# A hybrid attention and RWKV step: cached latents loaded in blocks and turned by VectorE

## The chip, the cores and the metric

The kernel runs on one core of one Trainium2 chip. The metric is device microseconds of one execution, taken as the median of several runs; a profiled execution gives the trace.

## What is computed

The reference is one inference step of a one-layer decoder, for a prompt of 512 positions and for 8 sample sequences of 4 new positions each. A combined projection feeds a latent attention with 8 heads (group A) and an RWKV-7 recurrence with 8 heads (group B); both are gated, projected and added to the residual, and a gated per-layer embedding is added. All is float32. The part that this change is mostly about is the attention of the samples over 4096 cached positions each, 32 pages of 128 positions, found through a page table. A page holds 256 latent numbers and 32 rotary ones for each position:

```python
def step(carry, phys):
    c_blk = cache_ckv[layer, phys]
    kp_blk = cache_kpe[layer, phys]
    kn_blk, v_blk = _decompress(c_blk, w_ukv, g_kn)
    return _merge(carry, _attn_partial(qn, qp, kn_blk, kp_blk, v_blk, None)), None
```

`_decompress` multiplies the latents by `w_ukv` and normalises each head's keys by their root mean square; `_attn_partial` gives scores, their softmax and the weighted sum.

## The kernel before, in words

**Pages.** The 8 x 32 pages are taken in 64 groups of four, `u` = 0 to 63, and each group in four slots `t` = 0 to 3. For a group SyncE (SP) reads four page numbers from SBUF into registers (`page_numbers`, L416), issues four loads of 128 KB each into `c_ring` (`latent_pages`, L422; page `x` goes to partitions 32x to 32x+31, four positions a partition, 1 KB each) and four loads of 16 KB into `r_ring` (L437). The ring has four places; SP waits until the weighted sum of the group four back has read its place (`vv_ps`, L431 to L432).

TensorE turns the latents so that latent numbers lie on partitions: for each half `k` of the 256 numbers four transposes (`turn_c`, L455) into one PSUM bank, which VectorE (k = 0, L618) and ScalarE (k = 1, L543) copy to `c_T`. The two halves share the bank, so the second waits for the copy of the first. In each slot `norms` (L500) multiplies 128 positions of `c_T` by `wk`, 512 wide; ScalarE squares the result (L554) and VectorE sums it by heads (L627). `turn_r` (L464) turns the rotary part in slot 2, `dots` (L468, L472) makes the products with the queries in slot 3, VectorE copies them out (L622), multiplies in the scales, adds, and takes the maximum. One group later ScalarE makes the weights, two groups later TensorE turns them (L484) and makes the weighted sum `values` (L489) from `c_ring`, which VectorE merges (L660).

**Order.** Each engine's page work is a generator, and a `Stream` runs it beside the other work: `on_pe.go(n)` in another stage's code gives the next n slots. Each engine thus has one fixed order of page slots and other work. The other work comes in stages: the input projection and its preparation (`for p in range(RWC)`), with no pages until its end; the prompt's recurrence in chunks; the samples' recurrence; the prompt's latents; the prompt's attention (L2559 to L2577); and a tail. After each stage stands `recycle()`, a barrier of all engines (L207). What is left of the pages runs alone, then the tail runs without pages. SP issues the loads of a stage on the same queue as the pages, in the order of its program.

**Other lines.** In the prompt's attention a second product (L2560) adds the causal mask to the scores in PSUM. At the start SP loads four tiles of the prompt's rows (L718), then the first weights (L725). The matrix `wk` is copied by ScalarE out of `wukv`, the latent weights. L290 is the helper that issues every store. L1145 and L647 are elementwise operations of VectorE, L1289 the first transposes of the input rows.

## Time and profile before

| | |
|---|---|
| median of 3 runs | 1370.22 us (1369.78 to 1373.98) |
| profiled execution | 1373.91 us |
| its span, first to last instruction | 1372.0 us |
| TensorE busy | 1301.0 us (95%) |
| VectorE, ScalarE, GpSimd busy | 707.8, 459.9 and 150.8 us |
| TensorE's mean granted clock | 0.973 of full |

Instructions are named by their line in the kernel. Busy time leaves out waiting, register work and the issuing of DMAs, so SP has no busy time on the page; what its queue does is read from its order of time (SPq stands for a sequencer's instruction).

### The profile page before, as it was taken

What the parts mean: (1) busy time and instruction counts of PE and PEld (TensorE: products, weight loads), DVE (VectorE), ACT (ScalarE), POOL (GpSimd) and SP (SyncE); (2) the same over time, 40 slices, a digit from 0 to 9 for tenths busy, and PEclk for the clock granted to TensorE, in tenths of its full rate; (3) what the DMA queues carried; (4) which work ended last, traced back from release to release, by engine and by line L of the source; (5) the groups of instructions that cost most, each with busy time, mean ns of one, the idle gap of its engine ahead of it and who ended that gap; (6) DMA issues with size and microseconds to landing.
All of it is one profiled execution on the core that took longest, in us unless ns stands there. A gap on an engine that the chain in (4) does not pass through costs nothing. (4 is left out here: it accounts for less than half of the span.)

```text
span 1372.0 us, 26075 instructions
## 1 busy us (share of the span) xinstructions
PE 1301.0 (95%) x9543; PEld 750.1 (55%) x9543; DVE 707.8 (52%) x1749; ACT 459.9 (34%) x1108; POOL 150.8 (11%) x182
## 2 busy tenths in 40 slices
PE   5999999699999999999989999999999999989898
PEld 3545677556666666555445445666544444445343
DVE  3001436644665656555737876667666666520321
ACT  3001343233343433332434433434344444310220
POOL 0000314400020201114402230000000000000000
PEclk9999999789999999999999999999999999998999
DMA  5422121101111111131141113221334221101000
GB/s 206 155 74 54 32 62 32 52 19 37 37 37 37 37 37 37 37 71 36 40 129 41 40 39 113 97 90 43 86 112 116 68 69 53 49 0 35 16 16 35
DMA packets 82995, 81.49 MB, mean 59 GB/s; under 512 B 18946, under 2 KB 76611, under 8 KB 82868
## 3 DMA queue, kind: packets, MB, share of 16 engines
q1 hardware_dynamic: 80452, 73.87, 18.1%
q10 hardware_dynamic: 2416, 5.96, 1.2%
q8 instruction: 76, 1.25, 0.4%
q14 instruction: 51, 0.42, 0.1%
HBM read 75.72 MB, written 4.07 MB: 58 GB/s over the span
## 5 line engine op out<-in xcount | busy, mean ns | idle before, releaser
L500 PE MATMUL PS<-wk,c_T 128*128 128x512 f32 x1024 | 500.8, 612 | 0.0
L627 DVE TENSOR_REDUCE ssq<-sq__69 128x8 f32<-128x512 f32 x256 | 175.4, 685 | 221.1 <-ACT sq__69 L554 218.7
L500 PEld LDWEIGHTS PS<-wk,c_T 128*128 128x128 f32 x1024 | 176.3, 192 | 163.0 <-issue 145.7
L554 ACT ACTIVATE sq__69<-PS 128x512 f32<-128x512 f32 x256 | 152.8, 597 | 320.5 <-PE PS L500 320.2
L455 PE MATMUL PS<-cst,c_ring 128*128 128x128 f32 x512 | 83.0, 287 | 24.7 <-DVE c_ring L663 10.1
L1470 PE MATMUL PS<-xnT,w_ring 128*128 128x276 f32 x416 | 104.7, 409 | 0.0
L455 PEld LDWEIGHTS PS<-cst,c_ring 128*128 128x128 f32 x512 | 60.4, 147 | 69.7 <-issue 45.0
L1304 PE MATMUL PS<-w_ring,xnT 128*128 128x424 f32 x256 | 95.3, 530 | 2.1 <-DMA w_ring<-in_w_in 2.1
L1470 PEld LDWEIGHTS PS<-xnT,w_ring 128*128 128x128 f32 x416 | 79.9, 195 | 21.9 <-issue 4.1
L1304 PEld LDWEIGHTS PS<-w_ring,xnT 128*128 128x128 f32 x256 | 48.5, 193 | 46.8 <-issue 44.3
L2655 PE MATMUL PS<-w_g,nT 128*128 128x512 f32 x128 | 56.0, 594 | 0.0
L618 DVE COPY c_T<-PS 128x512 f32<-128x512 f32 x64 | 43.7, 683 | 16.8 <-PE PS L455 16.6
L977 DVE COPY nat<-PS 128x424 f32<-128x424 f32 x8 | 4.8, 598 | 78.1 <-PE PS L1304 78.1
L543 ACT COPY c_T<-PS 128x512 f32<-128x512 f32 x64 | 37.3, 582 | 23.1 <-PE PS L455 23.0
L489 PE MATMUL PS<-c_ring,ew 128*32 128x257 f32 x512 | 41.2, 393 | 0.2 <-ACT ew L575 0.2
L472 PE MATMUL PS<-c_T,qp 128*32 128x128 f32 x1024 | 41.2, 279 | 0.0
L2655 PEld LDWEIGHTS PS<-w_g,nT 128*128 128x128 f32 x128 | 24.1, 190 | 30.9 <-issue 30.9
L2931 ACT ACTIVATE pr<-PS,mx 128x128 f32<-128x128 f32 (+3 forms) x32 | 16.9, 527 | 64.2 <-DVE mx L2781 64.2
L1251 POOL TENSOR_TENSOR diff<-cur 128x512 f32<-128x512 f32 x13 | 17.4, 1338 | 187.0 <-DVE cur_s L1155 176.1
L660 DVE SCALAR_TENSOR_TENSOR acc<-acc,ms,PS 128x257 f32<-128x257 f32 x64 | 30.4, 474 | 12.8 <-PE PS L489 12.8
L2847 DVE TENSOR_TENSOR yo<-PS,sgate 128x1024 f32<-128x1024 f32 (+1 forms) x5 | 5.1, 1012 | 59.5 <-ACT sgate L2963 41.0
L1151 DVE COPY cur<-PS 128x236 f32<-128x236 f32 x13 | 5.2, 400 | 58.8 <-PE PS L1470 51.7
(534 smaller groups left out, 1873.3 us busy)
## 6 DMA issues: line engine op xcount, KB each, us to landing
c_ring<-in_cache_ckv SPq DMA_DIRECT2D x256, 128.0 KB, 2.8
w_ring<-in_w_in SPq DMA_DIRECT2D x4, 1696.0 KB, 14.4
w_ring<-in_w_in SPq DMA_DIRECT2D x9, 512.0 KB, 5.0
r_ring<-in_cache_kpe SPq DMA_DIRECT2D x256, 16.0 KB, 1.8
w_o<-in_w_out SPq DMA_DIRECT2D x8, 512.0 KB, 3.7
w_g<-in_w_ple_gate SPq DMA_DIRECT2D x8, 512.0 KB, 3.6
xn<-in_x_prompt SPq DMA_DIRECT2D x4, 512.0 KB, 7.0
w_ring<-in_w_in SPq DMA_DIRECT2D x2, 1024.0 KB, 5.8
```

The lines of the kernel that those rows point to most:

```text
L455: mm = pe.transpose(PS[:, TURN, t * P:(t + 1) * P], c_ring[:, u % RING, t, k * P:(k + 1) * P], ident)
L472: mm = pe.matmul(PS[t * QH:(t + 1) * QH, TURN, 2 * P:3 * P], qp[:, k, u // STEPS, :], c_T[:, u % 2, k, t * P:(t + 1) * P], start=(k == 0), ...
L489: mm = pe.matmul(PS[t * QH:(t + 1) * QH, MISC, at_v], ew[:, t * QH:(t + 1) * QH], c_ring[:, u % RING, t, :], start=True, stop=True)
L500: mm = pe.matmul(PS[:, NORM[v % 2], :], c_T[:, u % 2, k, t * P:(t + 1) * P], wk[:, k], start=(k == 0), stop=(k == 1))
L543: nc.scalar.copy(c_T[:, u % 2, 1, :], PS[:, TURN, :]).then_inc(k1_sb, 1)
L554: nc.scalar.activation(sq_[:, v % 2, :], PS[:, NORM[v % 2], :], ACT.Square).then_inc(no_sb, 1)
L618: dve.tensor_copy(c_T[:, u % 2, 0, :], PS[:, TURN, :]).then_inc(k0_sb, 1)
L627: dve.tensor_reduce(ssq[:, u % 2, t * H:(t + 1) * H], sq_[:, v % 2, :].rearrange("p (h c) -> p h c", h=H), AX.X, ALU.add).then_inc(red_sb, 1)
L660: dve.scalar_tensor_tensor(out=acc[:, b, :], in0=acc[:, b, :], scalar=ms[:, 3:4], in1=PS[:, MISC, at_v], op0=ALU.mult, op1=ALU.add).then_i ...
L1304: mm = pe.matmul(PS[:, u % 4, 0:w], xnT[:, k, i * P:(i + 1) * P], w_ring[:, c % 2, k, 0:w], start=(k == 0), stop=(k == KD - 1))
L1470: mm = pe.matmul(PS[:, 2 * (p % 2) + part, 0:t1 - t0], w_ring[:, wc % 2, k, at_:at_ + P], xnT[:, k, t0:t1], start=(k == 0), stop=(k == KD ...
L2655: mm = pe.matmul(PS[:, g_bank(i) + half, :], nT[:, i % 2, k, :], w_g[:, k, half * 512:(half + 1) * 512], start=(k == 0), stop=(k == KD - 1))
```

## The change

- The latents are loaded twice. `latent_pages` stays, for the weighted sums, with a ring of two places in place of four. `latent_blocks` loads them a second time into `c_blocks`: each page in four DMAs, one for each block of 64 latent numbers, 32 partitions x 4 positions x 256 bytes. They run three groups ahead, so that the page numbers of a group are read a second time.
- VectorE turns them: two `transpose` instructions a group, each a grid of 32 x 32 blocks, write `c_T` from SBUF. The 512 transposes of TensorE and their copies out of PSUM go. `wk` has its rows in the order of the blocks and is loaded from HBM in eight DMAs on SP's queue; ScalarE's copy goes.
- In the slots of a group `turn_r` moves from slot 2 to slot 0 and `dots` from slot 3 to slot 1, ahead of `values`. Copying the dots moves from VectorE to ScalarE.
- The chunks, the samples' recurrence and the prompt's latents become functions that run in one block, without the two barriers between them.
- The causal mask is added by VectorE in PSUM before the maximum, and the second product goes.
- At the start the first weights are loaded behind the first tile of rows, and the first projections and the preparation's terms are put in another order on each engine (left out below).

```diff
 NSTEP = BS * STEPS
-RING = 4
+RING = 2
+R_RING = 4
 QH = H * TS
 NORM, TURN, MISC = (0, 1), 2, 3
 CHUNK_SLOTS = (NT - 1) * 17
-SEQ_SLOTS = 23
+SEQ_SLOTS = 24
...
         assert place.at <= w_ring_at
         pages_at = place.at = w_ring_at
+        c_blocks = place("c_blocks", [P, RING, GT, GT, KVL // 4])
...
-        ahead_pages = 3
+        blocks_ahead, pages_ahead = 2, 1
 
...
+        def latent_blocks(u, page):
+            for x in range(GT):
+                rows_x = io["cache_ckv"][bass.ds(page[x], 1)].rearrange("o (p t) c -> (o p) t c", t=GT)
+                for g in range(4):
+                    nc.sync.dma_start(c_blocks[32 * g:32 * g + 32, u % RING, :, x, :],
+                                      rows_x[:, :, g * (KVL // 4):(g + 1) * (KVL // 4)]).then_inc(b_in[u % RING], 16)
+
+        def rope_pages(u, page):
+            for x in range(GT):
+                p4 = slice(32 * x, 32 * x + 32)
+                nc.sync.dma_start(r_ring[p4, u % R_RING, :],
+                                  io["cache_kpe"][bass.ds(page[x], 1)].rearrange("o (p t) c -> (o p) (t c)", t=GT)
+                                  ).then_inc(r_in[u % R_RING], 16)
+
         def pages_sp():
             sp = nc.sync
+            for u in range(blocks_ahead):
+                rope_pages(u, page_numbers(u))
+            for u in range(pages_ahead, RING):
+                latent_pages(u, page_numbers(u))
+            sp.wait_ge(ct_sb, 1)
+            page = page_numbers(RING)
+            latent_blocks(RING, page)
+            rope_pages(RING, page)
+            yield
             for u in range(NSTEP):
-                page = page_numbers(u)
                 if u >= RING:
+                    page = page_numbers(u)
                     sp.wait_ge(vv_ps, u - RING + 1)
                     sp.sem_inc(slot_taken, 1)
-                if u >= ahead_pages:
                     latent_pages(u, page)
-                for x in range(GT):
-                    p4 = slice(32 * x, 32 * x + 32)
-                    sp.dma_start(r_ring[p4, u % RING, :],
-                                 io["cache_kpe"][bass.ds(page[x], 1)].rearrange("o (p t) c -> (o p) (t c)", t=GT)
-                                 ).then_inc(r_in[u % RING], 16)
+                v = u + RING + 1
+                if v < NSTEP:
+                    page = page_numbers(v)
+                    sp.wait_ge(ct_sb, v - RING + 1)
+                    sp.sem_inc(slot_taken, 1)
+                    latent_blocks(v, page)
+                    if v >= R_RING:
+                        sp.wait_ge(tn_ps, v - R_RING + 1)
+                    rope_pages(v, page)
                 yield
 
         def pages_pe():
             pe = nc.tensor
 
-            def turn_c(u, k):
-                if k == 0:
-                    pe.wait_ge(c_in[u % RING], 16 * GT * (u // RING + 1))
-                    if u == 1:
-                        pe.wait_ge(k1_sb, 1)
-                    if u >= 2:
-                        pe.wait_ge(rp_sb, u - 1)
-                else:
-                    pe.wait_ge(k0_sb, u + 1)
-                for t in range(GT):
-                    mm = pe.transpose(PS[:, TURN, t * P:(t + 1) * P], c_ring[:, u % RING, t, k * P:(k + 1) * P], ident)
-                mm.then_inc((k0_ps, k1_ps)[k], 1)
-
             def turn_r(u):
-                pe.wait_ge(r_in[u % RING], 16 * GT * (u // RING + 1))
-                if u + 1 < NSTEP:
-                    pe.wait_ge(k1_sb, u + 2)
-                else:
+                pe.wait_ge(r_in[u % R_RING], 16 * GT * (u // R_RING + 1))
+                if u >= 1:
                     pe.wait_ge(rp_sb, u)
-                pe.transpose(PS[:, TURN, 0:P], r_ring[:, u % RING, :], ident).then_inc(tn_ps, 1)
+                pe.transpose(PS[:, TURN, 0:P], r_ring[:, u % R_RING, :], ident).then_inc(tn_ps, 1)
 
             def dots(u):
+                pe.wait_ge(ct_sb, u + 1)
                 pe.wait_ge(tn_sb, u + 1)
                 pe.matmul(PS[:, TURN, P:2 * P], q_rope[:, u // STEPS].rearrange("p x q -> p (x q)"), r_T[:],
...
 
             def values(u):
+                if u == 0:
+                    pe.wait_ge(ring_ready, 1)
+                pe.wait_ge(c_in[u % RING], 16 * GT * (u // RING + 1))
                 pe.wait_ge(ew_sb, u + 1)
                 for t in range(GT):
...
 
-            pe.wait_ge(ring_ready, 1)
-            turn_c(0, 0)
-            turn_c(0, 1)
+            yield
+            yield
             for u, t in slots:
-                ahead = u + 1 < NSTEP
                 if t == 0:
-                    if ahead:
-                        turn_c(u + 1, 0)
+                    turn_r(u)
                     if u >= 2:
                         turn_weights(u - 2)
                 if t == 1:
-                    if ahead:
-                        turn_c(u + 1, 1)
+                    dots(u)
                     if u >= 2:
                         values(u - 2)
-                if t == 2:
-                    turn_r(u)
-                    if u >= 1:
-                        turn_scale(u - 1)
-                if t == 3:
-                    dots(u)
+                if t == 2 and u >= 1:
+                    turn_scale(u - 1)
                 norms(u, t)
                 yield
...
+
+            def dotted(u):
+                if u >= 1:
+                    act.wait_ge(top_sb, u)
...
                 nc.scalar.copy(ew[:], PS[:, MISC, at_t]).then_inc(ew_sb, 1)
 
-            turned_c(0)
+            yield
+            yield
             for u, t in slots:
-                ahead = u + 1 < NSTEP
                 if t == 0:
+                    turned_r(u)
                     if u >= 2:
                         turned_weights(u - 2)
                     if u >= 1:
                         roots(u - 1)
-                    square(u, t)
-                if t == 1:
-                    if ahead:
-                        turned_c(u + 1)
-                    square(u, t)
-                if t == 2:
-                    turned_r(u)
-                    square(u, t)
                 if t == 3:
                     if u >= 1:
                         weights(u - 1)
-                    square(u, t)
+                    dotted(u)
+                square(u, t)
                 yield
...
 
             def turned_c(u):
-                dve.wait_ge(k0_ps, u + 1)
-                dve.tensor_copy(c_T[:, u % 2, 0, :], PS[:, TURN, :]).then_inc(k0_sb, 1)
-
-            def dotted(u):
-                dve.wait_ge(rp_ps, u + 1)
-                dve.tensor_copy(dots_s[:].rearrange("p x c -> p (x c)"), PS[:, TURN, P:3 * P]).then_inc(rp_sb, 1)
+                dve.wait_ge(b_in[u % RING], 16 * GT * 4 * (u // RING + 1))
+                if u >= 2:
+                    dve.wait_ge(rp_ps, u - 1)
+                    dve.wait_ge(no_ps, (u - 1) * GT)
+                parts_c = c_blocks[:, u % RING].rearrange("p t x (k c) -> p k (t x) c", k=2)
+                dve.transpose(c_T[:, u % 2, 0, :].rearrange("p (b q) -> p b q", q=32), parts_c[:, 0])
+                dve.transpose(c_T[:, u % 2, 1, :].rearrange("p (b q) -> p b q", q=32), parts_c[:, 1]).then_inc(ct_sb, 1)
 
             def reduce(u, t):
...
             dve.memset(c_ring[:, :, :, KVL:KVL + 1], 1.0).then_inc(ring_ready, 1)
-            turned_c(0)
+            yield
             for u, t in slots:
                 ahead = u + 1 < NSTEP
                 if t == 0:
@@ -673,8 +682,6 @@
                     merge(u - 2)
                 if t == 2 and u >= 1:
                     score(u - 1)
-                if t == 3:
-                    dotted(u)
                 reduce(u, t)
                 yield
...
 
         whole_slots = len(slots) + 1
-        on_sp = Stream(pages_sp(), lambda slot: min(NSTEP, max(RING, (slot - 2) // GT + RING - 1)))
+        on_sp = Stream(pages_sp(), lambda slot: min(NSTEP + 1, slot // GT + 1))
...
+                for i in range(1, NT - 1):
+                    tile_in(i)
+                sp.dma_start(xn[0:NS, NT - 1, :], io["x_sample"]).then_inc(x_in[NT - 1], 16)
+                sp.dma_start(stx[:], io["state_shift"]).then_inc(x_in[NT], 16)
                 weights(1)
                 sp.wait_ge(xn_ready, NT)
...
+                        for g in range(4):
+                            for k in range(2):
+                                c0 = g * (KVL // 4) + 32 * k
+                                nope = io["w_ukv"][c0:c0 + 32, :].rearrange("i (h c) -> i h c", h=H)[:, :, 0:NOPE]
+                                sp.dma_start(wk[32 * g:32 * g + 32, k].rearrange("p (h c) -> p h c", h=H), nope
+                                             ).then_inc(wk_in, 16)
                     if n == 5:
                         sp.wait_ge(xT_ps, NT + 1)
...
                 sp.wait_ge(rw_ps, sum(c <= len(chunks) - 2 for c in chunk_of))
-                for u in range(ahead_pages):
-                    latent_pages(u, page_numbers(u))
+                for u in range(blocks_ahead):
+                    page = page_numbers(u)
+                    latent_blocks(u, page)
+                    if u < pages_ahead:
+                        latent_pages(u, page)
                 sp.wait_ge(rw_ps, RWC)
...
+        def chunk_sp(sp):
...
+                chunk_sp(sp)
+                seqs_sp(sp)
+                lat_sp(sp)
...
-        recycle()
...
                         pe.wait_ge(pr_sb, u - 1)
-                    pe.matmul(bank(u % 2)[:, 0:w], qT[:, h, i * P:(i + 1) * P], k_T[:, h, 0:w], start=True, stop=False)
-                    pe.matmul(bank(u % 2)[:, w - P:w], ident, con("causal"), start=False, stop=True).then_inc(sc_ps, 1)
+                    pe.matmul(bank(u % 2)[:, 0:w], qT[:, h, i * P:(i + 1) * P], k_T[:, h, 0:w], start=True, stop=True
+                              ).then_inc(sc_ps, 1)
...
                     dve.wait_ge(sc_ps, u + 1)
+                    V(dve.tensor_tensor(bank(u % 2)[:, w - P:w], bank(u % 2)[:, w - P:w], con("causal"), ALU.add))
                     dve.tensor_reduce(mx[:, u % 2, 0:1], bank(u % 2)[:, 0:w], AX.X, ALU.max, negate=True).then_inc(mx_sb, 1)
 
```

## Rows read from the trace of the kernel before

**Rows 1.** The page's busy time of each engine, share of the span, instructions.
```profile
span 1372.0 us, 26075 instructions
PE 1301.0 (95%) x9543; PEld 750.1 (55%) x9543; DVE 707.8 (52%) x1749; ACT 459.9 (34%) x1108; POOL 150.8 (11%) x182
```
**Rows 2.** Stretches: length, busy us of PE, PEld, DVE, ACT, POOL; clock; DMA; GB/s.
```profile
240.00:275.00 35.00, 23.33 (x98) 18.24 (x99) 24.10 (x37) 8.41 (x15) 17.15 (x13) 0.76 0.17 51
...
0.00:275.00 275.00, 246.86 (x1024) 158.56 (x1025) 96.38 (x207) 69.62 (x132) 54.17 (x61) 0.96 0.26 83
275.00:965.00 690.00, 662.10 (x6765) 402.01 (x6764) 427.05 (x1073) 265.64 (x672) 96.67 (x121) 0.98 0.18 52
965.00:1191.00 226.00, 226.00 (x1214) 111.53 (x1213) 140.81 (x392) 96.05 (x251) 0.00 (x0) 1.00 0.27 79
1191.00:1372.00 181.00, 166.06 (x545) 77.97 (x543) 43.53 (x79) 28.58 (x53) 0.00 (x0) 0.94 0.07 25
```
**Rows 3.** Chain of waits in order of time: start us, us, what; a group's first product.
```profile
849.90 1.92 PE PS L500 x4
...
865.99 1.92 PE PS L500 x4
...
968.34 1.91 PE PS L500 x4
...
978.20 1.91 PE PS L500 x4
```
**Rows 4.** SP's queue in order of time, pages alone: start us, us, instruction, count.
```profile
998.17 2.83 SPq L422 DMA_DIRECT2D c_ring<-in_cache_ckv  x4
1001.19 2.20 SPq L437 DMA_DIRECT2D r_ring<-in_cache_kpe  x4
...
1008.03 2.88 SPq L422 DMA_DIRECT2D c_ring<-in_cache_ckv  x4
1011.09 1.94 SPq L437 DMA_DIRECT2D r_ring<-in_cache_kpe  x4
```
**Rows 5.** SP's own waits: who waited for whom, us in total, times, longest.
```profile
SPq L432 <- PE PS L489: 330.7, 57, 15.7
...
SPq L738 <- PE PS L1314: 88.1, 4, 25.1
```
**Rows 6.** Groups of instructions by line: busy us, mean ns; idle before, and releaser.
```profile
L455 PE MATMUL PS<-cst,c_ring 128*128 128x128 f32 x512 | 83.0, 287 | 24.7 <-DVE c_ring L663 10.1 <-PEq L207 5.8 <-DVE dots_s L622 4.2
...
L618 DVE COPY c_T<-PS 128x512 f32<-128x512 f32 x64 | 43.7, 683 | 16.8 <-PE PS L455 16.6
...
L622 DVE COPY dots_s<-PS 128x256 f32<-128x256 f32 x64 | 26.7, 416 | 8.7 <-PE PS L472 8.5
...
L647 DVE TENSOR_TENSOR sc<-dots_s,PS 128x128 f32<-128x128 f32 x64 | 17.8, 279 | 13.9 <-PE PS L480 13.6 <-issue 0.2
...
L2560 PE MATMUL PS<-cst 128*128 128x128 f32 x64 | 12.3, 273 | 0.0
...
L1145 DVE TENSOR_TENSOR BT<-BT,ip 128x544 f32<-128x544 f32 x4 | 6.0, 1491 | 0.1
```
**Rows 7.** Single lines on SP's queue: duration ns min/median/max, first and last start.
```profile
L422 SPq DMA_DIRECT2D c_ring<-in_cache_ckv x256: 563/572/1386, 241.3 to 1168.2; - x128
...
L437 SPq DMA_DIRECT2D r_ring<-in_cache_kpe x256: 315/316/1716, 261.9 to 1170.5; - x128
...
L290 SPq DMA_DIRECT2D out_wkv_sample<-s_nat x8: 595/650/685, 676.0 to 690.5; - x8
L290 SPq DMA_DIRECT2D out_wkv_prompt<-wkv_t x1: 699/699/699, 582.2 to 582.2; - x1
```
**Rows 8.** SP's queue in order of time, at the first page loads, merged.
```profile
241.35 14.16 SPq L422 DMA_DIRECT2D c_ring<-in_cache_ckv  x12
```
**Rows 9.** The page's DMA issues: count, KB each, median us to landing.
```profile
c_ring<-in_cache_ckv SPq DMA_DIRECT2D x256, 128.0 KB, 2.8
...
s_nat<-in_state_wkv SPq DMA_DIRECT2D x1, 1024.0 KB, 8.3
```
**Rows 10.** Waits of the engines: us in total, times, longest.
```profile
PE PS L1289 <- DVE xn L962: 12.0, 1, 12.0
...
PE PS L455 <- PEq L207: 5.8, 1, 5.8
```

More of the change, by code:

```diff
@@ L1305, in project @@
                                        start=(k == 0), stop=(k == KD - 1))
+                        if c == 0 and k == KD // 2 - 1:
+                            turn(i + 1)
                     mm.then_inc(nat_ps, 1)
@@ L1328, in _ @@
                 turn(0)
-                turn(1)
-                project(0)
-                turn(2)
-                project(1)
-                turn(3)
-                project(2)
-                turn(4)
-                project(3)
+                for u in range(NM):
+                    project(u)
                 turn(5)
@@ new lines, in chunk_pe @@
+                mm.then_inc(l_ps, 1)
+                for h in range(H):
+                    for ck in HALVES:
+                        mm = pe.matmul(eight(2, ck)[:, at_head(h), :], gram[ck, at_head(h), 2, :],
+                                       vn[ck, i, h * HN:(h + 1) * HN], start=True, stop=True)
+                mm.then_inc(w_ps, 1)
+                on_pe.go(2)
+                pe.wait_ge(low_sb, 3 * i + 1)
+                products(0, gram[:, :, 0], low[:, 0])
+                products(1, low[:, 0], gram[:, :, 0]).then_inc(y2_ps, 1)
@@ new lines, in chunk_pe @@
+                on_pe.go(1)
+                pe.wait_ge(u5_sb, i + 1)
+                pe.wait_ge(low_sb, 3 * i + 3)
+                turns(3, ua)
+                products(0, low[:, 2], ua).then_inc(t5_ps, 1)
+                on_pe.go(1)
+                pe.wait_ge(t5_sb, i + 1)
+                products(1, pa[:, 0], pa[:, 1]).then_inc(u6_ps, 1)
+                on_pe.go(1)
+                pe.wait_ge(u6_sb, i + 1)
+                for o in range(H):
+                    for ck in HALVES:
+                        mm = pe.matmul(bank(2 + o // 4)[ck, (o % 4) * P:(o % 4 + 1) * P], ub[ck, o, :], aw[ck, o, :, :],
+                                       start=True, stop=True)
@@ new lines, in chunk_pe @@
+                mm.then_inc(rt_ps, 1)
+                for h in range(H):
+                    o, j, hs = at_head(h), h // 2, slice(h * HN, (h + 1) * HN)
+                    for c, ck in enumerate(HALVES):
+                        dst = bank(2 + c)[hp(h), j * HN:(j + 1) * HN]
+                        pe.matmul(dst, bk[ck, 1, hs], vn[ck, i, hs], start=True, stop=False)
+                        mm = pe.matmul(dst, bk[ck, 0, hs], nw[ck, o, 1, :], start=False, stop=True)
+                mm.then_inc(h_ps, 1)
@@ new lines, in chunk_pe @@
+                on_pe.go(1)
+                pe.wait_ge(rt_sb, i + 1)
+                pe.wait_ge(s_clear, 1)
+                for h in range(H):
+                    mm = pe.matmul(bank(0)[hp(h), h // 2 * HN:(h // 2 + 1) * HN], gt[hp(h), 0, h // 2, :],
+                                   st[hp(h), 2 * i % 3, h // 2, :], start=True, stop=True)
+                mm.then_inc(s_ps, 1)
+                pe.wait_ge(hc_sb, i + 1)
+                for h in range(H):
+                    o, j, hs = at_head(h), h // 2, slice(h * HN, (h + 1) * HN)
+                    for ck in HALVES:
+                        dst = eight(2, ck)[:, o, :]
+                        pe.matmul(dst, gram[ck, o, 1, :], nw[ck, o, 1, :], start=True, stop=False)
+                        mm = pe.matmul(dst, gram[ck, o, 3, :], vn[ck, i, hs], start=False, stop=True)
@@ new lines, in chunk_pool @@
+        def chunk_pool(pool):
+            a0 = CONST["dn16n"][0]
+            for i in range(NP):
+                pool.wait_ge(lc_sb, i + 1)
+                for x in range(3):
+                    mask = cst[:, a0 + x * HN:a0 + (x + 1) * HN].rearrange("p (o c) -> p o c", o=1).to_broadcast([P, H, HN])
+                    nc.gpsimd.tensor_tensor(low[:, x], raw_l[:], mask, ALU.mult).then_inc(low_sb, 1)
+                if i >= 1:
+                    gated(i - 1)
+            tk = slice(TP, TALL)
+            for x in range(2):
+                nc.gpsimd.tensor_copy(AR_s[:, x], AR[:, :, x, tk])
+            nc.gpsimd.tensor_copy(BT_s[:], BT[:, :, tk])
+            nc.gpsimd.tensor_copy(kT_s[:], kT[:, :, tk])
+            G(nc.gpsimd.tensor_copy(vT_s[:], vT[:, :, tk]))
+            pool.sem_inc(rows_kept, 1)
```

1541 lines of the change are left out of this document (751 added, 790 removed).

## The prediction

> **What bounds the kernel now.** I read four views, the broad ones first. The page gives TensorE 1301.0 of 1372.0 us busy [rows 1]. The stretches show that this is no average over different limits: TensorE is busy 247 of the first 275 us, 662 of the 690 us in which cached pages run beside other work, all 226 us of the pages alone, and 166 of 181 us of the tail [rows 2]. The chain of waits then gives the pace: one group u of four pages takes 978.20 - 968.34 = 9.86 us when alone and 865.99 - 849.90 = 16.09 us beside attention [rows 3]. So TensorE sets the end, and VectorE and ScalarE are covered. The view that decides this change is another one: the queue of SyncE (SP), which issues every page load. In the pages alone it issues four latent loads in 2.83 us, four rotary loads in 2.20 us, and starts the next group 9.86 us after the last one [rows 4]. It has slack, 330.7 us of waiting for a free ring slot in 57 waits [rows 5], but that is only 5.8 us a group.
>
> **The change, part by part.**
>
> *TensorE.* 512 transposes (L455) go, 83.0 us busy, eight a group, 83.0 / 64 = 1.30 us. In attention the 64 mask records (L2560) go, 12.3 us [rows 6]. Both lie on today's path. A group alone then needs 9.86 - 1.30 = 8.56 us of TensorE, beside attention 14.8 us. Putting the products with the queries in front of the weighted sums, with the rotary turn a slot or two earlier, only reorders these records: nothing, if TensorE stays the bound.
>
> *VectorE and ScalarE.* VectorE loses its 683 ns eviction (L618) and the 416 ns copy of the dots (L622), which goes to ScalarE in place of a like eviction there. It gains two transposes of 128x512 in SBUF. The trace shows no such operation. Bounds: nothing, if they run free beside other work; above, the slowest elementwise VectorE row of that width, 1491 ns (L1145) [rows 6]. I take 683 ns, the move of the same 128x512. A group then costs VectorE 2 x 0.683 - 0.683 - 0.416 = +0.27 us, at most +1.9, on 140.8 us busy in 226 us [rows 2]. That fits under 8.56 us a group. The mask's 32 additions on VectorE (279 ns each by L647 [rows 6]) hide behind TensorE's page work there.
>
> The change adds waits here. VectorE's transposes wait for the landing of 16 block loads in slot 0 of each group; behind them in its queue stand the scales of the last group, the sum by heads of this slot and the other stage's work. Through the squares' buffers TensorE's `norms` wait for those sums two slots later, so a late landing stops everything, work without pages too. `values` waits for its own latents and holds up `norms` behind it; those are issued ahead of the blocks and land first. What decides is when blocks land, and that is SP's.
>
> *SP.* This is the dear part. Before, a group costs SP four page-number reads and 8 DMAs. After, its latents are loaded twice: as now, in 4 DMAs, for the weighted sums, and in blocks for the turning, 4 pages x 4 column blocks = 16 DMAs of 32 KB. The page numbers are read twice as well, since blocks run three groups ahead of the other load. Prices, by rows:
> - A latent load holds the queue 572 ns, with address work around it [rows 7]; four take 2.83 us from the first start to the last end [rows 4], so one every (2.83 - 0.57) / 3 = 0.755 us.
> - A rotary load holds it 316 ns [rows 7]; four take 1.94 us [rows 4], 2.1 us with the step to the next.
> - Four page numbers: 12 latent loads with two readings between them take 14.16 us [rows 8]. Without the loads (3 x 2.83) that leaves 2.83 us each, less 0.2 us of address work: 2.6 us.
> - A block load is not in the trace. It has the latent load's shape, 32 partitions x 4 rows and an address from a register, with 256 B runs in place of 1 KB. Below stands the rotary load, one every 0.50 us; above, static stores with 256 B runs at 650 and 699 ns [rows 7], with 0.18 us of address work 0.83 to 0.88. I take 0.755, the row with the same shape: 16 x 0.755 = 12.1 us.
>
> A group then needs 2 x 2.6 + 4 x 0.755 + 12.1 + 2.1 + 0.2 (an estimate for its three waits) = 22.6 us of SP, against 8.56 to 14.8 us of TensorE. SP becomes the bound of every group, and TensorE waits for it. Its slack of 5.8 us a group does not hold what is added, 12.1 + 2.6 = 14.7 us.
>
> Not the transfers: a load of 1 MB in 256 B runs landed after 8.3 us [rows 9], and a group's blocks are half of that, 4.2 us at most. The Trainium skill ("DMA: Bandwidth & Descriptors", Rules for kernel authors) speaks against this part too: it wants many small transfers put together and calls those under 64 KB mostly overhead. The trace agrees for the issue, which costs a 128 KB latent load 0.755 us.
>
> *Moved work.* The first weights load ahead of tiles 1 to 3; TensorE's wait of 12.0 us for the first normalised rows [rows 10] bounds a gain, and tiles that come later a like loss: -12 to +12 us. I take -4. The eight DMAs that fill wk stand on SP ahead of a weight load, at 0.83 us each 7 us; they lie under SP's 88.1 us of waiting there [rows 5]. On VectorE the wait for the first blocks stands in the preparation, with two shifts queued behind it; SP starts page loads at 238.7 us (241.35 less 2.6 [rows 8]), the blocks land 2.6 + 12.1 + 2.8 us later, at 256. The preparation's reordering touches at most the 11.7 us that TensorE idled from 240 to 275 [rows 2]; SP does not wait for it, so I take 0. Two of four barriers go; TensorE waited 5.8 us at one [rows 10], so I count 10 us only where TensorE is the bound.
>
> **The sum**, against the profiled execution of 1373.9 us (span 1372.0), 3.7 us above the median of 1370.2:
> 1. SP starts page loads at 238.7 us.
> 2. Ahead of the steady run: blocks of five groups 60.5, two groups of latents 6.0, five of rotary loads 10.5, eight readings 20.8: 97.8, to 336.5.
> 3. 59 iterations that load both kinds (u = 2 to 60) x 22.6 = 1333, to 1670.
> 4. Some 40 other loads and stores on this queue, at about 0.5 us: 20, to 1690.
> 5. SP waits where it used to have slack: after a barrier the next group's latents wait for a weighted sum one or two slots on, and stores wait for sample work. No row prices this; from 0 to 60 us, I take 25, two or three slots at each of several places: 1715.
> 6. Landing 2.8 us [rows 9], then the last two groups at 8.56: 1735.
> 7. The tail as before, 1372 - 1191 = 181 [rows 2]: 1916. Outside the span +1.9, the front -4: **1914, say 1915 us**, 40% slower.
>
> What TensorE saves is spent in waiting. Its clock will fall too: from 240 to 275 us, busy 23.3 of 35, it was granted 0.76 between its two levels of 1.2 and 2.4 GHz [rows 2]. At 0.76 a group beside attention needs 14.8 / 0.76 = 19.5 us, still below 22.6, so I price it at nothing.
>
> **The rivals.**
> *A. Blocks issue as cheaply as rotary loads*, 0.50 us. For it: half the bytes a row of the rotary load and the same 32 partitions. Against: the latent load differs mainly by its four rows a partition, and blocks have those. 1024 x 0.255 = 261 us less: 1653.
> *B. Blocks are dearer*, like the other 256 B forms, 0.88 us: 1024 x 0.128 = 131 more, 2045. For it: both rows with such runs hold the queue for 595 ns and more. Against: they have 64 partitions and another dimension.
> *C. Issuing is hidden, TensorE stays the bound, and the kernel gets faster.* SP's other work is 10.5 us a group (22.6 - 12.1). Beside attention, with TensorE at 14.8, that leaves 4.3 us for 16 blocks, under 0.27 us each, less than the shortest interval of any row; from there on TensorE decides. Where pages are alone (226 / 9.86 = 23 groups), SP's 10.5 exceeds 8.56 even with blocks at nothing: 23 x 1.9 = 44 us. Then 1373.9 - 83.0 - 12.3 - 10 - 4 + 44 = 1309 us. The Trainium skill ("DMA: Bandwidth & Descriptors", Issuing engines are not separate DMA queues) says what this rival needs: that the sequencer's time to start a DMA is usually small beside the DMA itself. By that rule the sum would be C's. The trace disagrees for these small loads: 0.755 us of SP against 2.8 us to landing [rows 9], with one queue issuing them all.
>
> **How the numbers follow.** Forecast (a block every 0.65 to 0.83 us) 0.72; A 0.13; B 0.10; C 0.05. The range reaches from A without stalls (1630) to the forecast with 0.83 us blocks (+77) and more stalls (2030); C and the upper part of B stay out. Faster by over 0.3%, about what a measurement can tell from no change: 0.05, C alone. Within it: 0.01. Slower: 0.94, since even A is.
>
> **What would show it.** Right: in the changed kernel's SP queue, blocks follow each other every 0.75 us with hardly a wait; a group takes 22 to 23 us everywhere, also in the pages alone; VectorE's longest wait is for the landing of blocks, TensorE's busy share falls to about 1205 / 1915 = 63%, and its granted clock below 0.97. Wrong: SP still waits for ring slots, or a group takes 9 to 10 us when alone. If the interval is another, the time moves by 1024 times the difference. VectorE's transposes over 3 us each would make VectorE matter, which nothing here suggests.

## The result

| | before | after |
|---|---|---|
| median | 1372.1 us (1369.78 to 1374.93, 4 runs) | 1893.22 us (1889.36 to 1894.75, 4 runs) |
| ratio, 95% interval | | 1.379 (1.375 to 1.383) |
| span of the profiled execution | 1372.0 us | 1892.3 us |
| TensorE busy, mean granted clock | 1301.0 us, 0.973 | 1332.3 us, 0.841 |

The page of the kernel after (busy time by engine; then groups by line with busy us, mean ns, idle before and its releaser; last the DMA issues with count, KB each and us to landing):

```profile
span 1892.3 us, 28981 instructions
...
PE 1332.3 (70%) x8967; PEld 739.5 (39%) x8967; DVE 718.0 (38%) x1781; ACT 438.2 (23%) x1107; POOL 150.3 (8%) x182
...
L518 PE MATMUL PS<-wk,c_T 128*128 128x512 f32 x1024 | 577.8, 699 | 0.0
...
L628 DVE STREAM_TRANSPOSE c_T<-c_blocks 128x512 f32<-128x512 f32 x64 | 45.4, 710 | 491.2 <-DMA c_blocks<-in_cache_ckv 491.1
...
L629 DVE STREAM_TRANSPOSE c_T<-c_blocks 128x512 f32<-128x512 f32 x64 | 42.8, 669 | 0.0
...
c_blocks<-in_cache_ckv SPq DMA_DIRECT2D x1024, 32.0 KB, 2.1
```

No engine of the page is near full any more [rows 1]. VectorE turns a group in 1.38 us, but stood 491 us ahead of those turns, waiting for blocks. What sets the pace has no busy time on the page: SP's queue. Its order of time (start us, us, instruction, count) at the first steady group, in the pages alone, and at the end:

```profile
335.52 2.88 SPq L425 DMA_DIRECT2D c_ring<-in_cache_ckv  x4
340.88 12.52 SPq L433 DMA_DIRECT2D c_blocks<-in_cache_ckv  x16
...
1519.99 2.85 SPq L425 DMA_DIRECT2D c_ring<-in_cache_ckv  x4
1525.30 12.19 SPq L433 DMA_DIRECT2D c_blocks<-in_cache_ckv  x16
1537.67 1.94 SPq L439 DMA_DIRECT2D r_ring<-in_cache_kpe  x4
1542.09 2.86 SPq L425 DMA_DIRECT2D c_ring<-in_cache_ckv  x4
...
1697.85 13.85 SPq L425 DMA_DIRECT2D c_ring<-in_cache_ckv  x12
```

From 1519.99 to 1542.09 one group takes 22.1 us: 2.85 of latents, 12.2 of blocks, 1.94 of rotary loads, and two gaps of 2.5 us in which page numbers are read. Against the 9.86 us of [rows 4], nothing but blocks and one more reading has been added, and no gap is left over. SP's waits from 238 to 1695 us, the longest two (who waited for whom: us, times, longest):

```profile
SPq L458 <- PE PS L507: 3.3, 1, 3.3
SPq L208 <- PEq L208: 2.3, 2, 1.3
```

The 330.7 us in which SP waited for a free ring slot [rows 5] are used up. The other engines' waits from 275 to 1713 us show the reverse side:

```profile
ACT sq__69 L566 <- PE PS L518: 708.4, 189, 16.1
DVE c_T L628 <- DMA c_blocks<-in_cache_ckv: 480.7, 52, 13.2
...
PE PS L495 <- DVE acc L667: 337.1, 39, 12.8
```

Everything waits for the landing of blocks, through VectorE's queue, where sums and merges stand behind the turning. The stretches before, in and after attention, and the tail (length, busy us of PE, PEld, DVE, ACT, POOL; clock; DMA share; GB/s):

```profile
275.00:1058.00 783.00, 545.59 (x5699) 317.85 (x5697) 330.10 (x809) 203.56 (x519) 94.19 (x121) 0.82 0.22 55
1058.00:1210.00 152.00, 122.68 (x636) 71.31 (x637) 95.20 (x284) 45.81 (x146) 0.00 (x0) 0.91 0.32 90
...
1470.00:1713.00 243.00, 125.06 (x505) 56.44 (x506) 74.00 (x201) 44.31 (x125) 0.00 (x0) 0.73 0.22 56
1713.00:1893.00 180.00, 164.51 (x546) 77.67 (x544) 43.58 (x80) 28.58 (x53) 0.00 (x0) 0.95 0.07 25
```

All 520 us lie before the tail, which takes as long as before [rows 2]. The DMA engines are busy a fifth to a third of the time, so the data has room on the way. With TensorE busy half of the time, its granted clock falls to 0.73, between its two levels of 1.2 and 2.4 GHz. In the profiled executions of all runs, those below too, it is 0.99 or 1.00 in the first 235 us and 0.94 or 0.95 in the tail, so single runs can be set beside each other.

### The profile page after: what moved, and what is told of

The parts are those of the page before. It is cut to its first block and busy times, and to the rows that moved or that the text cites. A ratio compares the mean times of both kernels' runs of the same rounds, so it can differ in the third digit from the quotient of the medians.

```text
span 1892.3 us, 28981 instructions
## 1 busy us (share of the span) xinstructions
PE 1332.3 (70%) x8967; PEld 739.5 (39%) x8967; DVE 718.0 (38%) x1781; ACT 438.2 (23%) x1107; POOL 150.3 (8%) x182
## 2 busy tenths in 40 slices
DMA packets 232654, 115.83 MB, mean 61 GB/s; under 512 B 168578, under 2 KB 226243, under 8 KB 232500
## 5 line engine op out<-in xcount | busy, mean ns | idle before, releaser
L518 PE MATMUL PS<-wk,c_T 128*128 128x512 f32 x1024 | 577.8, 699 | 0.0
L518 PEld LDWEIGHTS PS<-wk,c_T 128*128 128x128 f32 x1024 | 214.5, 229 | 214.4 <-issue 200.7
L495 PE MATMUL PS<-cst,rep 128*128 128x128 f32 x64 | 25.8, 403 | 337.1 <-DVE acc L667 337.1
L628 DVE STREAM_TRANSPOSE c_T<-c_blocks 128x512 f32<-128x512 f32 x64 | 45.4, 710 | 491.2 <-DMA c_blocks<-in_cache_ckv 491.1
L495 PEld LDWEIGHTS PS<-cst,rep 128*128 128x128 f32 x64 | 11.8, 184 | 364.1 <-issue 363.0
L2607 PE MATMUL PS<-k_Tp,qTp 96*128 96x128 f32 (+3 forms) x64 | 23.7, 453 | 34.4 <-PEq L208 34.4
L2980 ACT ACTIVATE pr<-PS,mx 128x128 f32<-128x128 f32 (+3 forms) x32 | 16.9, 527 | 133.2 <-DVE mx L2830 133.2
L629 DVE STREAM_TRANSPOSE c_T<-c_blocks 128x512 f32<-128x512 f32 x64 | 42.8, 669 | 0.0
L2615 PE MATMUL PS<-cst,pr 128*128 128x128 f32 x80 | 15.9, 299 | 29.5 <-ACT pr L2980 29.5
L2607 PEld LDWEIGHTS PS<-k_Tp,qTp 96*128 96x128 f32 x64 | 13.2, 207 | 52.0 <-issue 50.1
L1839 POOL TENSOR_TENSOR low<-raw_l,cst 128x512 f32<-128x512 f32 x12 | 12.7, 1089 | 254.6 <-ACT raw_l L1794 254.6
## 6 DMA issues: line engine op xcount, KB each, us to landing
xn<-in_x_prompt SPq DMA_DIRECT2D x4, 512.0 KB, 10.7
```

Source lines behind the costliest of these rows:

```text
L495: pe.transpose(PS[:, MISC, at_t], rep[:], ident).then_inc(scale_ps, 1)
L518: mm = pe.matmul(PS[:, NORM[v % 2], :], c_T[:, u % 2, k, t * P:(t + 1) * P], wk[:, k], start=(k == 0), stop=(k == 1))
L628: dve.transpose(c_T[:, u % 2, 0, :].rearrange("p (b q) -> p b q", q=32), parts_c[:, 0])
L629: dve.transpose(c_T[:, u % 2, 1, :].rearrange("p (b q) -> p b q", q=32), parts_c[:, 1]).then_inc(ct_sb, 1)
```

## The experiments

My theory: SP's issuing, 0.75 us for each latent load whatever its bytes and some 2.4 us for each set of page numbers, sets the pace of every group. Rivals: the transfers (bytes, or packets of 256 bytes), VectorE's turning, and the joined stages with the other small parts. Times from one run each unless a ratio stands with them; the kernel before took 1374 to 1378 us in the median beside them.

**The rest of the change, without the second loading**

```diff
-RING = 2
-R_RING = 4
+RING = 4
...
-        def latent_blocks(u, page):
...
+            def turn_c(u, k):
...
-                                c0 = g * (KVL // 4) + 32 * k
+                                c0 = k * P + 32 * g
```

> The change without its first part: pages are loaded once and turned by TensorE in the order of the kernel before; the mask on VectorE, the joined stages, the loads of the weights and the preparation's order stay as changed. Theory, SP's issuing of the second load costs everything: nothing of the slowdown is left, and the forecast's small terms decide, 12.3 us of mask records, 10 of barriers and 4 of the front less than before: about 1346 us, 0.98 of before; 1335 to 1372 would fit. Rival, the joined stages or the mask's additions stop TensorE and make up a good part of the 521 us: over 1500 us.

Measured: 1352.19 us, ratio 0.982 (0.981 to 0.984): faster than both kernels, than the one before by 1.8%. The whole loss belongs to the second loading and what goes with it. The forecast size, 1346, was close, but not from the terms that I gave it, as these lines show: the key products of the pages (`norms`), then the score products of attention (x count: ns min/median/max, first to last start). Before:

```profile
L500 PE MATMUL PS<-wk,c_T x1024: 592/592/1061, 274.3 to 1190.4; 128*128 128x512 f32 x171
...
L2559 PE MATMUL PS<-k_Tp,qTp x64: 272/432/595, 833.2 to 956.6; 96*128 96x128 f32 x16, 96*128 96x256 f32 x16, 96*128 96x384 f32 x16, 96*128 96x512 f32 x16
```

and this kernel:

```profile
L500 PE MATMUL PS<-wk,c_T x1024: 592/592/1223, 260.5 to 1173.0; 128*128 128x512 f32 x171
...
L2603 PE MATMUL PS<-k_Tp,qTp x64: 272/483/634, 819.8 to 940.9; 96*128 96x128 f32 x16, 96*128 96x256 f32 x16, 96*128 96x384 f32 x16, 96*128 96x512 f32 x16
```

Pages start 13.8 us earlier (274.3 to 260.5): that is the front and the preparation's order, which I had put at 4 and 0. From there to attention it takes 559.3 us and took 558.9, but with one more slot of page work in it (528 key products for 524; a slot is 2.5 us in the pages alone). So two barriers fewer give some 2 us, where I had counted 10. Attention is 2.3 us shorter (123.4 to 121.1), where I had counted 12.3 for the mask.

**Page numbers read once**

```diff
+            if u in kept_pages:
+                return kept_pages.pop(u)
             b, j = divmod(u, STEPS)
-            return [nc.sync.value_load(
+            kept_pages[u] = [nc.sync.value_load(
...
```

> The changed kernel, but SP reads each group's four page numbers once and keeps them in registers until the second use. The DMAs, their bytes and packets and VectorE's work are the same. Theory, SP's time sets the pace: a set of four readings holds SP for about 2.4 us, so 60 of them are 144 us: 1893 - 144 = about 1750 us, and a group alone takes 20 us and not 22.4. Rival, the block transfers or their small packets set the pace: no change, 1885 to 1895. Rival, VectorE's transposes do: no change.

Measured: 1734.64 us, ratio 1.260 (1.257 to 1.263), 158.6 us less than the changed kernel. Bytes, packets and DMAs are those of the changed kernel. SP's queue, pages alone:

```profile
1405.58 12.95 SPq L438 DMA_DIRECT2D c_blocks<-in_cache_ckv  x16
1418.72 1.94 SPq L444 DMA_DIRECT2D r_ring<-in_cache_kpe  x4
1420.84 2.55 SPq L430 DMA_DIRECT2D c_ring<-in_cache_ckv  x4
1425.88 11.81 SPq L438 DMA_DIRECT2D c_blocks<-in_cache_ckv  x16
```

The gap ahead of the latents is gone: this group takes 20.3 us, and from group 44 to 60 the mean is 19.9 us, for 22.4 in the changed kernel. Work that moves no data at all, four register loads on SP, is worth 2.5 us a group of end time. The transfers and VectorE cannot explain that.

**Half of the issues, and half of the bytes with all issues**

```diff
-                for g in range(4):
+                for g in range(4 if u < RING else 2):
...
```

> The changed kernel with 8 block loads a group in place of 16: from the third group on only the blocks of latent numbers 0 to 127 are loaded, and the other two quarters of c_blocks keep what the first two groups left there; everything else runs. Theory, SP's issuing: 8 x 0.747 = 6.0 us less for each of 62 groups, 1893 - 371 = 1522 us (1510 to 1570, because TensorE's 14.8 us a group beside attention come near). Rival, bytes on the way: also faster, by less, since DMA engines are busy only a quarter of the time. Rival, VectorE's turning: no change.

```diff
+                    n = KVL // 4 if u < RING else KVL // 8
-                    nc.sync.dma_start(c_blocks[32 * g:32 * g + 32, u % RING, :, x, :],
-                                      rows_x[:, :, g * (KVL // 4):(g + 1) * (KVL // 4)])
+                    nc.sync.dma_start(c_blocks[32 * g:32 * g + 32, u % RING, :, x, 0:n],
+                                      rows_x[:, :, g * (KVL // 4):g * (KVL // 4) + n])
```

> The changed kernel with 16 block loads a group of half the size: from the third group on each brings only the first 32 of its 64 latent numbers, 128 bytes a run; the other half of c_blocks keeps what the first two groups left. Theory, SP's issuing: the number of DMAs is the same, so 1880 to 1900 us. Rival, bytes on the way: as fast as with half of the issues, 1520 to 1700 us.

Measured: 1516.95 us with half of the issues, 1893.21 us with half of the bytes. The page's DMA line of the first:

```profile
DMA packets 161218, 99.44 MB, mean 66 GB/s; under 512 B 97154, under 2 KB 154819, under 8 KB 161076
```

and of the second:

```profile
DMA packets 232655, 99.57 MB, mean 53 GB/s; under 512 B 168579, under 2 KB 226244, under 8 KB 232501
```

The same bytes, 376 us apart. Halving the size of a block is worth nothing, halving their number 8 x 0.747 us for each of 62 groups. This pair leaves packets open: 496 block loads fewer are 71436 packets fewer, 144 each. The run before closes that, and the first one below with blocks on ScalarE, each with the changed kernel's packets (232646 and 232656 for 232654). Nor do packets set what a load costs SP, as a row of the kernel before shows, 1 MB in 4096 runs of 256 bytes where a block load has 128:

```profile
L1919 SPq DMA_DIRECT2D s_nat<-in_state_wkv x1: 667/667/667, 586.0 to 586.0; - x1
```

It holds SP for 667 ns, a block load for 564.

**VectorE turns twice**

```diff
+                for k in range(2):
+                    V(dve.transpose(c_T[:, u % 2, k, :].rearrange("p (b q) -> p b q", q=32), parts_c[:, k]))
                 dve.transpose(c_T[:, u % 2, 0, :].rearrange("p (b q) -> p b q", q=32), parts_c[:, 0])
```

> The changed kernel with both of VectorE's transposes made twice in every group, one behind the other: 128 operations of some 0.69 us more, 88 us on VectorE. Theory, SP's issuing: between a landing and the next TensorE has slack, 1885 to 1905 us. Rival, the turning on VectorE sets the pace: 1893 + 88 to 100 = 1980 us and more.

Measured: 1890.46 us. The 91 us more of VectorE work lie inside its wait for blocks, so the turning does not set the pace of the whole. It does in one place. The rotary transpose opens a group on TensorE (start us, us); in attention, after a barrier where SP had got ahead, the changed kernel has

```profile
1074.84 0.28 PE L478 MATMUL PS<-cst,r_ring 128*128 128x128 f32 x1
...
1090.51 0.28 PE L478 MATMUL PS<-cst,r_ring 128*128 128x128 f32 x1
...
1106.19 0.28 PE L478 MATMUL PS<-cst,r_ring 128*128 128x128 f32 x1
```

and this kernel

```profile
1070.17 0.28 PE L478 MATMUL PS<-cst,r_ring 128*128 128x128 f32 x1
...
1087.09 0.28 PE L478 MATMUL PS<-cst,r_ring 128*128 128x128 f32 x1
...
1104.00 0.28 PE L478 MATMUL PS<-cst,r_ring 128*128 128x128 f32 x1
```

15.7 us a group become 16.9: there VectorE is in the way, and the next two runs say what that costs.

**No block loads at all**

```diff
-                    latent_blocks(v, page)
...
-                dve.wait_ge(b_in[u % RING], 16 * GT * 4 * (u // RING + 1))
+                dve.wait_ge(b_in[u % RING], 16 * GT * 4)
```

> The changed kernel without block loads from the third group on (the turning works on what the first two groups left), and with page numbers read once a group; VectorE still turns every group. Theory: SP needs 2.4 + 3.0 + 2.1 = 7.5 us a group, TensorE sets the pace again, a group alone takes 8.56 us and the time is what rival C of the prediction gives without its last term, 1374 - 83 - 12 - 10 - 4 = 1265 us (1250 to 1300). Rival, the turning on VectorE or the new slot order costs by itself: groups of 10 us and more alone, over 1340 us.

Measured: 1310.5 us, 45 above the expected 1265. TensorE sets the pace again: a group alone takes 8.84 us, for 8.56 expected. Its key products and its score products:

```profile
L521 PE MATMUL PS<-wk,c_T x1024: 592/592/1220, 271.2 to 1129.2; 128*128 128x512 f32 x171
...
L2610 PE MATMUL PS<-k_Tp,qTp x64: 272/483/631, 799.0 to 919.7; 96*128 96x128 f32 x16, 96*128 96x256 f32 x16, 96*128 96x384 f32 x16, 96*128 96x512 f32 x16
```

Against the kernel with only the rest: pages start 10.7 us later, since TensorE's page work now begins with the rotary transpose, and TensorE waits 16.5 us for the first rotary loads, which SP issues behind two groups of blocks; the 33 groups before attention save 31.5 us, 0.95 each; attention saves 0.4; the 23 groups alone save 22.6 us, 0.98 each (209.5 for 232.1). So taking TensorE's transposes away, with the new order of slots, was worth some 54 us, not the 83.0 us of their busy time [rows 6], and that much only if loading cost nothing.

**The mask alone**

```diff
-                    pe.matmul(bank(u % 2)[:, w - P:w], ident, con("causal"), start=False, stop=True).then_inc(sc_ps, 1)
...
+                    V(dve.tensor_tensor(bank(u % 2)[:, w - P:w], bank(u % 2)[:, w - P:w], con("causal"), ALU.add))
```

> The kernel before with one part of the change: VectorE adds the causal mask and TensorE's second product goes. Theory: 64 records, 12.3 us, less on the engine that sets the end: 1374 - 12 = 1362 us, ratio 0.991. Rival, VectorE's addition stands in the way of the maximum and the products that wait for it: no change or slower, 0.998 and more.

Measured: 1372.46 us, ratio 0.998 (0.997 to 0.999): some 2.7 us (0.8 to 4.7) and not 12.3; the rival was right. The chain of waits in one attention group by its parts, before (854 to 870 us):

```profile
by line: PE PS L500 45.4%; PE PS L2559 13.5%; PE PS L2577 12.6%; PE PS L2567 6.8%; PE PS L2560 5.6%; PE PS L455 5.5%; PE PS L472 3.6%; PE PS L489 3.6%; PE PS L468 1.7%; PE PS L464 0.8%; PE PS L484 0.7%; PE PS L480 0.7%
```

and with the mask on VectorE (854 to 872 us):

```profile
by line: DVE ssq L627 15.2%; DVE mx L2782 11.9%; PE PS L500 10.7%; issue 10.4%; ACT sq__69 L554 10.2%; ACT pr L2932 8.5%; DVE PS L2781 6.9%; DVE nat L2797 6.6%; PE PS L2567 3.6%; PE PS L2577 3.4%; PE PS L472 3.2%; DVE mx L2793 1.8%; PE PS L
```

All TensorE before; led by VectorE after. A group there goes from 16.09 [rows 3] to 15.7 us and stays there whatever else is taken from TensorE: 15.7 too without transposes, 15.5 in the kernel with only the rest.

**Other issuers**

```diff
-                    latent_blocks(v, page)
+                    latent_blocks(v, page, (0, 1))
...
+                v = u + RING + 1
+                if t in (1, 2) and v < NSTEP:
+                    act.wait_ge(ct_sb, v - RING + 1)
+                    latent_blocks(v, page_numbers(v, (1 + t,), act), (1 + t,), act)
...
```

> The changed kernel, but ScalarE reads two of a group's four page numbers itself and issues their 8 block loads, in slots 1 and 2 of the group three ahead; SP issues the other 8. Bytes, packets and VectorE's work are the same. Theory, SP's issuing: SP has 8 x 0.747 = 6.0 us less a group, ScalarE some 7.2 us more on 6.9 busy: a group takes about 16.5 us, 1893 - 61 x 6.0 = 1527 us (1450 to 1620, as ScalarE's issuing may delay its squares). Rival, the transfers: no change. Rival, both sequencers share one unit that issues: no change either, but with longer intervals between SP's loads.

> Both together: ScalarE issues half of the blocks, and SP reads each page number once. Theory: SP needs 22.4 - 6.0 - 2.4 = 14.0 us a group, ScalarE about 14.1, TensorE beside attention 14.8 at full clock: no engine is far ahead any more, and the gains stop adding up; 1380 to 1470 us, 1420 the likeliest, so still no better than before. Rival, the transfers: no change from 1893.

Measured: 1559.24 us, ratio 1.133 (1.131 to 1.136), with half of the blocks on ScalarE; 1538.4 us, ratio 1.118 (1.116 to 1.120), with numbers read once as well. The first is the theory's; the second gains only 21 us more and lies 68 us above its range. There SP waits for ring slots again (154.2 us from 238 to 1400), and another engine is late. ScalarE and TensorE in order of time:

```profile
1213.16 2.99 ACTq L440 DMA_DIRECT2D c_blocks<-in_cache_ckv  x4
1216.27 0.20 ACT L587 ACTIVATE ms<-ms 128x1 f32<-128x1 f32 x1 [3.52 <-issue]
...
1216.67 0.35 ACT L566 COPY dots_s<-PS 128x256 f32<-128x256 f32 x1
1216.93 0.60 ACT L573 ACTIVATE sq__69<-PS 128x512 f32<-128x512 f32 x1
...
1217.17 0.45 PE L485 MATMUL PS<-cst,r_ring 128*128 128x128 f32 x1 [5.14 <-ACT dots_s L566]
```

Four loads and a number hold ScalarE for 3.5 us; the copy of the dots and the square behind them come late, and TensorE stands 5.1 us for them. From 1100 to 1356 us it does so 15 times in 17 groups, 71.6 us in all.

```diff
...
+            @block.gpsimd
+            def _(pool):
+                for v in range(first_pool, NSTEP):
+                    page = page_numbers(v, pool)
+                    pool.wait_ge(ct_sb, v - RING + 1)
+                    latent_blocks(v, page, pool)
```

> The changed kernel, but from group 36 on, 28 groups, GpSimd, which has no work in the last stage, reads the page numbers and issues all 16 block loads; SP keeps the latents and the rotary loads, 10.1 us a group. Bytes, packets and VectorE's work are the same. Theory, issuing sets the pace on whichever engine does it: a group takes 16 times GpSimd's interval between two loads plus its readings of 2.4 us. No row shows GpSimd's interval: at SP's 0.747 us a group takes 14.4 us and the time is 1893 - 28 x 8.0 = 1669 us; at 1.25 us, 22.4 us, nothing is gained; above that it is slower than 1893, at 2 us by 28 x 12 = 336 us. Rival, the transfers set the pace: no change at any interval below 1.25 us.

Measured: 1628.99 us. GpSimd's queue in the pages alone:

```profile
1233.78 9.69 POOL L436 DMA_DIRECT2D c_blocks<-in_cache_ckv  x16 [2.31 <-issue]
1245.77 9.08 POOL L436 DMA_DIRECT2D c_blocks<-in_cache_ckv  x15 [2.29 <-issue]
```

A block every 0.61 us ((9.69 - 0.55) / 15) and 2.3 us of readings: 12 us a group, so the formula of the expectation gives 1893 - 28 x 10.3 = 1605, and 1634 with the eight groups of attention at 15.7, where VectorE is in the way (8 x 3.6 more). The same 32 KB on another sequencer bring 264 us back. This run alone would not exclude packets: on GpSimd's queue a load is 16 packets of 2 KB and 16 of 4 bytes, where SP's is 128 of 256 bytes and 16 of 4. The runs on ScalarE, with SP's packets, exclude them. The Trainium skill ("DMA: Bandwidth & Descriptors", Rules for kernel authors) says that spreading DMAs over issuing engines saves only the sequencer's time to issue them; the trace agrees, and here that time was all there was to save.

**The kernel before, with its latents in 16 loads**

```diff
+                for g in range(4):
+                    cols_g = slice(g * (KVL // 4), (g + 1) * (KVL // 4))
+                    nc.sync.dma_start(c_ring[p4, u % RING, :, cols_g], rows_x[:, :, cols_g]).then_inc(c_in[u % RING], 16)
```

> The kernel before with nothing added: the same bytes go to the same places and TensorE turns them, but each page's latents are loaded by four DMAs of 32 KB (256 byte runs) in place of one of 128 KB. Theory, SP's issuing: a group costs SP 2.4 + 16 x 0.747 + 2.1 + 0.2 = 16.7 us, so a group alone takes 16.7 and not 9.86 us; 238.7 + 64 x 16.7 + 50 for other loads and waits, the last groups and the tail, 181 + 20: about 1560 us (1520 to 1610). Rival, the price lies in loading the bytes twice: 1370 to 1380 us, no change.

Measured: 1771.12 us, 211 above the expectation. The same data in the same places, nothing turned by VectorE, and the kernel before loses some 396 us by nothing but cutting each latent load in four. The rival falls, but the size was wrong: a group took 20 us, not 16.7. SP's waits from 238 us on name the missing 3.5 us:

```profile
SPq L433 <- PE PS L490: 205.8, 59, 15.0
```

The sum that frees a ring slot stands in TensorE's queue behind the transposes of the next group, and these wait for the load just issued. So issuing and landing took turns. That was a guess until the order was changed:

```diff
                 if t == 1:
-                    if ahead:
-                        turn_c(u + 1, 1)
                     if u >= 2:
                         values(u - 2)
+                    if ahead:
+                        turn_c(u + 1, 0)
...
```

> The kernel before with its latents loaded by 16 DMAs a group, as in the run that took 1771 us in place of the expected 1560, and with one order changed: in slot 1 the weighted sum of the group two back comes ahead of the transposes of the next group's latents (these move to slots 1 and 2, the rotary turn to slot 3). Loads and bytes are the same. Theory: there SP waited 205.8 us in 59 waits, 3.5 us a group, for that sum, which stood in TensorE's queue behind transposes that wait for the landing of the load before; so issuing and landing took turns. With the sum in front SP should hardly wait, a group takes 16.7 to 17.5 us, and the time is 1771 - 59 x 3.3 = about 1575 us (1550 to 1610). Rival, 16.7 us of SP is not what a group needs and the 20 us have another cause (dearer issues, the transfers): 1750 us and more.

Measured: 1624.07 us, 147 us less, with 158 us less of that wait:

```profile
SPq L433 <- PE PS L490: 48.1, 13, 17.1
```

A group alone now takes some 17.1 us. The time is 14 above the range, and the 48 us of waits that remain, up to 17.1 us each, are what I had not left room for.

## Why the prediction was right, and where its steps were not

**The bound, and SP's price per group: right.** A block follows the last after 0.747 us in the median, against 0.755 taken from the latent load; readings take 2.3 (the gaps of 2.5 less 0.18 of address work), against 2.6. From 335.52 to 1697.85 us SP goes through 59 iterations: 1362.3 us. Without 22.3 us of 39 other DMAs and 7.8 us of waits, 22.6 us each, the figure of the forecast. The row with the same shape was the right one to take, and size did not matter: 128 KB, 32 KB and 16 KB of that shape cost SP the same. Rivals A (0.50) and B (0.88) fall with this interval.

**The sum was 20 us too high** (1914 for the 1894.1 us of the profiled execution). Start of the steady run 333 (335.5 less a reading) for 332.5 (336.5 with the front's -4); the 59 iterations 1332 for 1333; other loads 22 for 20; landing and last groups from 1695 to 1713, 18 for 20; tail 179 for 181. The mis-sized term is 5, SP's waits: 8 us for the 25 chosen in 0 to 60. I had argued that a ring of two and the barriers would stop SP; but TensorE never has a backlog in this kernel, so the sum that SP wants is long done. The other waits of barriers moved to TensorE, which has nothing to lose there.

**TensorE's savings: the step that would have misled, had it mattered.** 1.30 us a group was busy time divided by groups. The chain of waits prices four of them at 0.44 us, 0.88 a group (the 5.5% of 16 us above), and the runs give 0.95 to 0.98. "Beside attention 14.8 us" is wrong altogether: VectorE's chain stands at 15.7, 0.4 below TensorE's 16.09, so that of 12.3 us for the mask 2.7 arrived and of the transposes there 0.4. That the mask's additions hide behind TensorE's page work failed for the same reason: 33 busy us of 48 on VectorE there (854 to 902 us) look like room, but its operations stand in a row between products that wait for them.

**Moved work.** VectorE's price per transpose, 683 ns taken, 710 and 669 measured; hidden, as said. The front's 4 us came: SP's first page load starts at 237.29 us in the changed kernel, at 241.35 before [rows 8], and they are in the end time, since SP is the bound. The barriers' 10 us and the preparation's 0 were nearly exchanged: some 2, and some 10 of the 13.8 with the front taken off. In the changed kernel these two hardly show, because SP waits 7.8 us in all from 238 to 1695 us.

**Rival C** named 1309 us for the case that issuing costs nothing, and the run without blocks took 1310.5. That is chance: its 83 was 54, its 12.3 and 10 were some 2 each, its 4 for the front was 13.8 with the preparation, its 44 for SP's other work was not there, because that run reads numbers once, and 11 us of late start were not in it. What holds is the size of the prize. Turning by VectorE could have won 42 us (1352.19 to 1310.5), and the loads that it needs, with the second reading of the numbers, cost 583 (1893.22 to 1310.5).

**The signs.** Interval, group time, VectorE's wait and the fallen clock came as written. TensorE's busy share did not: 70% and not 63%. At the lower clock the same key product takes 699 ns in the mean; before it was

```profile
L500 PE MATMUL PS<-wk,c_T 128*128 128x512 f32 x1024 | 500.8, 612 | 0.0
```

so 1332 us of busy time hold less work than 1301 did. I had priced the clock at nothing, which is right for the end and wrong for the share.

## What to carry to other kernels

Count DMAs and register reads per unit of work for each issuing engine, as you count busy time: a queue that issues everything has a pace of its own (here 0.75 us a load, 2.3 us for four page numbers), and the page shows no busy time for it. When a step is taken off the bounding engine, price it by its share of the chain of waits, not by its busy time, and look at which engine's chain stands next below (here 0.4 us below). And where a queue becomes the bound, look for a wait in it that hangs on the landing of its own last load, since that adds the landing to every round.

## What the runs showed of the hardware that was not expected

- GpSimd issued the same 32 KB loads every 0.61 us, faster than SP's 0.747, though in 32 packets each where SP's had 144. SP's own interval between blocks did not change beside it or beside ScalarE's (0.746 to 0.748 in the median of every run with blocks).
- A load's price on SP did not depend on its bytes: 564 to 572 ns of queue time in the median for 128, 256 or 1024 byte runs alike, 316 only for the rotary load, which has one run a partition. Nor did the number of runs set it: 667 ns for 4096 of them, 564 for 128. The Trainium skill ("Perfetto Trace Analysis", What "DMA-bound" means) names the issuing sequencer as one of the things a kernel can be bound on, and the trace agrees; large descriptors, which it calls what matters in that case, are not what the runs show: with descriptors of half the size the time was the same 1893 us, with half as many DMAs of the same descriptors 376 us less, and the load of 4096 runs held SP for 667 ns.
